# RWKV-7 blocks of a hybrid decoder step: next block's operands and last block's group norm moved beside the block's inverse

## The chip, the cores and the metric

One Trainium2 chip, one of its cores. The metric is the device time of one execution in microseconds (us), lower is better. Blocks are counted from 0.

## The reference

One layer of a decoder, on a prompt of 1024 tokens and 8 single-token samples that share all weights (width 1024). The layer projects the normed input, runs three groups of heads in parallel (HGRN2, Mamba-2, RWKV-7), mixes them with an output projection and ends with a SwiGLU feed-forward part. Everything is float32. What matters here is the RWKV-7 group, four heads of 64:

```
S_t = S_{t-1} diag(exp(w_t)) + (S_{t-1} (-kk_t)) (kk_t * a_t)^T + v_t k_t^T     # state, value x key, per head
o_t = S_t r_t
o   = (o - mean(o)) * rsqrt(var(o) + 64e-5) * ln_g + ln_b      # group norm over a head's 64 values
o   = o + sum(r * k * r_k) * v                                  # the bonus
o   = o * g                                                     # g: a low-rank gate
```

r, k, v, w, a and g come from the projected row and the row before it (token shift).

## The kernel before

**Stages.** The kernel has a start (conditioning, first norm), then a first phase that projects the input and runs RWKV-7, a second phase with HGRN2 and Mamba-2, and the feed-forward part. Phases are divided by barriers (`end_phase`). This document is about the first phase. Each engine has an instruction queue of its own that runs in order, and they meet at semaphores.

**Dense work.** A projection is cut into units of 128 output columns, and a unit into three quanta of 344 tokens. A quantum is 24 matmuls (`dense`, L1209; for each of 8 contraction tiles three products, since float32 is split in a high and a low part: L1249 to L1251). Two PSUM banks take turns, so a quantum can start only when the quantum two before it has been brought out (`bring_out`, on ScalarE). Weights come in by DMA; ScalarE casts the high part (L1804) and GpSimd subtracts for the low part (L1010), one unit ahead. For the 18 quanta of kind `xbc` ScalarE copies into a staging buffer (L1836), VectorE runs a 4-tap convolution on it (`conv`, L2246: L2261, L2263 twice, L2264, and on the third quantum of a unit five small ones for the samples), and GpSimd issues a store of the result (L1023). There is one result buffer, ACC, so a convolution waits for the store of the one before it. ScalarE copies an `xbc` quantum only when VectorE has finished the convolution before it.

**RWKV-7.** The prompt goes through in 8 blocks of 128 tokens (two chunks of 64). For a block b the stages are:

- front, of the next block: `mix` (VectorE: token shift, L2519 to L2526), `lin` (ScalarE: L1959 to L1961), `lora` (TensorE: L1358, L1359), `gates` (ScalarE: sigmoids; VectorE: L2529), `rs` (ScalarE: L1975, L1979), `decays` (VectorE: L2604 to L2538), `decay` (ScalarE: three exponentials into EB, ENB and BM, L2020 to L2022; VectorE: ten operations that make the operands AR, BK and VZ, L2616 to L2622, and the bonus input, L2542, L2544);
- `turn` (TensorE: transposes of AR and BK, the products of L1386 and L1392, the transpose of VZ, the bonus sum L1399; ScalarE: copies L2026, L2029; VectorE: masks and the first level of the inverse, L2630 to L2642, and the bonus, L2647);
- `inv1` to `inv5`, the levels of a triangular inverse: TensorE L1408, ScalarE copies (L2032), TensorE L1415 and L1417, VectorE puts the result into X and Y (L2652, L2654);
- `fold`: TensorE L1426, L1431 and L1438, with copies by ScalarE (L2035, L2037) and by VectorE (L2658);
- `seq0`, `seq1`, a chunk each: TensorE L1454, VectorE adds to UV (L2665), TensorE L1463 to L1466, VectorE updates the state ST (L2670, and L2673, which reads EB);
- `post`, the group norm of the block: VectorE copies the output (L2553), TensorE sums over the head (L1474), VectorE centres and squares (L2556, L2557), TensorE sums (L1474), ScalarE makes the scale (L1982, L1984), VectorE scales, adds the bonus and gates (L2559 to L2565).

**Order.** The order of all of this is one list, `PLAN1` (L762 to L804), that all engines walk, each issuing its part of an item. It is written out by hand: `turn(b)`, `mix(b+1)`, `inv1(b)`, `lin(b+1)`, `inv2(b)`, `lora(b+1)`, `inv3(b)`, `gates(b+1)`, `inv4(b)`, `rs(b+1)`, `inv5(b)`, `decays(b+1)`, `fold(b)`, `seq0(b)`, `seq1(b)`, `post(b)`, `decay(b+1)`. `BEHIND` says behind which items one whole dense quantum is put (`fill1`; the bringing out of the quantum before it comes behind it in the list). One further quantum per block, the spread one, is cut in eight pieces (`piece`, L1257: three matmuls, L1271 to L1273), which TensorE runs ahead of its waits in `fold`, `seq0`, `seq1` and `post`; the bringing out of the quantum before the spread one comes in the list only behind `post`. After the 8 blocks `rw_final` transposes the final states.

**Buffers that tie stages.** OS and OSQ lie in the memory of BK, BON is ENB and RSV is EB; so `decay(b+1)` waits for the last step of `post(b)` (L2019), and `turn(b+1)` on TensorE too (L1379).

Of the kernel before, what the change touches and what calls it, by code (L numbers as in the profile page):

```python
# [80 lines left out]
for _name, _n in ROWS1 + ROWS2:  # L81
# [9 lines left out]
RW_DVE = ['masked', 'inv0', 'inv1', 'inv2', 'inv3', 'inv4', 'inv5', 'W1', 'U0', 'S0', 'U1', 'S1', 'o', 'centred', 'out']  # L91
RW_PE = ['turned', 'A', 'N', 'vturned', 'P1', 'XY1', 'P2', 'XY2', 'P3', 'XY3', 'P4', 'XY4', 'P5', 'XY5', 'T1',
         'PT', 'W1', 'U0', 'S0', 'U1', 'S1', 'mean', 'var']
RW_ACT = ['turned', 'vturned', 'P1', 'P2', 'P3', 'P4', 'P5', 'T1', 'PT', 'var']
# [51 lines left out]
def kernel_program(nc, ins, outs):  # L146
# [86 lines left out]
    with ctx:  # L233
# [340 lines left out]
        rw_act = sem("rw_act")  # L574
        smp_dve = sem("smp_dve")
# [210 lines left out]
        for item in rw_list:  # L786
# [397 lines left out]
        def _(pe):  # L1184
# [179 lines left out]
            def rw(stage, b):  # L1364
# [6 lines left out]
                B0, B1, B2, B3 = BK8[4:8]  # L1371
                if stage == 'lora':
# [3 lines left out]
                elif stage == 'turn':  # L1376
                    pe.wait_ge(rwf_dve, step(RWF_DVE, 'operands', b))
                    if b:
                        pe.wait_ge(rw_dve, step(RW_DVE, 'out', b - 1))  # L1379
# [8 lines left out]
                    last.then_inc(rw_pe, 1)  # L1388
                    pe.wait_ge(*A('turned'))
# [79 lines left out]
                elif stage == 'post':  # L1469
                    rw_norm_sums(BLK, V, rw_pe)  # L1470
# [1601 lines left out]
```

## Time and profile before

| | us |
|---|---|
| median of 3 runs | 1969.73 |
| lowest, highest | 1968.95, 1971.1 |
| profiled execution | 1966.37 |
| its span, first to last instruction | 1964.6 |

The span and what lies around it make up the profiled execution's time; the rows are from that execution. Engines: PE is TensorE, PEld its weight loads, DVE is VectorE, ACT is ScalarE, POOL is GpSimd, SP the queue that issues most loads. A time in a row is counted from the start of the span. A row of the stretches view gives a stretch's bounds and its length, then the busy time, with the number of instructions that touch the stretch, of PE, PEld, DVE, ACT and POOL, then the granted TensorE clock as a share of 2.4 GHz, the share of the DMA engines' time and GB/s. A row of the waits view says who waited for whom: us in total, times, longest.

### The profile page before, as it was taken

The numbers are of one execution on the slowest core, as the hardware profiler recorded it, in microseconds if no ns is written. First come the engines' busy times: TensorE is split into PE (matmuls) and PEld (weight loads), VectorE is DVE, ScalarE is ACT, GpSimd is POOL, SyncE is SP. The second block draws the span as 40 slices with busy tenths as digits, with TensorE's granted clock in tenths as the row PEclk, the third lists the DMA queues.
The fourth block names the chain that finished last, engine by engine and source line by source line (L and its number), as shares of the span: only waits on it lengthen the run. The fifth ranks groups of instructions, "written<-read, shape, count | busy, mean of one in ns | idle before, by whom it ended". The sixth has DMA issues, their size and how long they took to land.

```text
span 1964.6 us, 32180 instructions
## 1 busy us (share of the span) xinstructions
PE 1658.0 (84%) x13599; PEld 1496.1 (76%) x13599; DVE 977.4 (50%) x2112; ACT 588.8 (30%) x1055; POOL 255.6 (13%) x333
## 2 busy tenths in 40 slices
PE   4898988878888446678798878999969999999995
PEld 2898777767777323347687777998969999999995
DVE  5414534775544157667666635455553332433334
ACT  2313323322332132132343424434332222221222
POOL 3501000211010212013233340000000000000000
PEclk9898999889899657578898998999979999999998
DMA  7110000110110144342122242434312232221311
GB/s 296 44 54 22 23 23 20 46 39 27 44 45 30 39 170 146 119 125 65 41 68 60 66 144 70 118 109 121 120 48 76 59 89 63 86 74 56 93 48 54
DMA packets 199302, 149.23 MB, mean 76 GB/s; under 512 B 6479, under 2 KB 187200, under 8 KB 198136
## 3 DMA queue, kind: packets, MB, share of 16 engines
q1 hardware_dynamic: 188482, 120.67, 20.4%
q0 software_dynamic: 7728, 23.27, 3.4%
q10 hardware_dynamic: 2950, 3.24, 0.5%
q8 instruction: 108, 1.77, 0.4%
q14 instruction: 34, 0.28, 0.1%
HBM read 134.03 MB, written 13.18 MB: 75 GB/s over the span
## 4 chain that ended last, share of the span: by engine, by line
PE 67%; DVE 20%; ACT 6%; issue 3%; DMA 2%; POOL 0%; SPq 0%; POOLq 0%; DVEq 0%; ACTq 0%
PE bank L1249 17%; PE bank L1250 16%; PE bank L1251 16%; PE bank L1188 3%; ACT WHI L1804 1%; PE bank L1631 1%; PE bank L1632 1%; PE bank L1408 1%; PE bank L1415 1%; PE bank L1386 1%; PE bank L1463 1%; PE bank L1417 1%; PE bank L1464 1%; PE bank L1358 1%; PE bank L1563 1%
## 5 line engine op out<-in xcount | busy, mean ns | idle before, releaser
L1249 PE MATMUL bank<-HBH,WHI 128*128 128x328 f32 (+1 forms) x832 | 262.0, 315 | 14.2 <-DVE HBL L2360 10.1
L2243 DVE TENSOR_TENSOR WLO<-RAW,WHI 128x1024 fp32r<-128x1024 f32 (+4 forms) x149 | 152.3, 1025 | 235.4 <-ACT WHI L1804 234.8
L1804 ACT CAST WHI<-RAW 128x1024 fp32r<-128x1024 f32 (+4 forms) x210 | 187.9, 898 | 245.2 <-PE bank L1251 235.6
L1250 PE MATMUL bank<-HBL,WHI 128*128 128x328 f32 (+1 forms) x832 | 260.5, 313 | 0.0
L1251 PE MATMUL bank<-HBH,WLO 128*128 128x328 f32 (+1 forms) x832 | 259.6, 312 | 0.0
L1249 PE MATMUL bank<-HHI,WHI 128*128 128x344 f32 x568 | 190.8, 336 | 22.4 <-ACT STG L1836 9.6
L1010 POOL TENSOR_TENSOR WLO<-RAW,WHI 128x1024 fp32r<-128x1024 f32 (+1 forms) x61 | 131.5, 2158 | 477.6 <-ACT WHI L1804 477.6
L1250 PE MATMUL bank<-HLO,WHI 128*128 128x344 f32 x568 | 184.1, 324 | 0.0
L1251 PE MATMUL bank<-HHI,WLO 128*128 128x344 f32 x568 | 184.0, 324 | 0.0
L1249 PEld LDWEIGHTS bank<-HBH,WHI 128*128 128x128 f32 x832 | 157.9, 190 | 15.9 <-issue 15.6
L1251 PEld LDWEIGHTS bank<-HBH,WLO 128*128 128x128 f32 x832 | 158.1, 190 | 0.0
L1250 PEld LDWEIGHTS bank<-HBL,WHI 128*128 128x128 f32 x832 | 157.9, 190 | 0.2
L1249 PE MATMUL bank<-HAH,WHI 128*128 128x384 f32 x416 | 146.9, 353 | 11.1 <-DVE HAL L2420 6.2
L1251 PE MATMUL bank<-HAH,WLO 128*128 128x384 f32 x416 | 143.0, 344 | 0.8 <-issue 0.8
L1250 PE MATMUL bank<-HAL,WHI 128*128 128x384 f32 x416 | 143.4, 345 | 0.0
L1249 PEld LDWEIGHTS bank<-HHI,WHI 128*128 128x128 f32 x568 | 109.5, 193 | 28.7 <-ACT STG L1836 12.4
L1249 PE MATMUL bank<-GBH,WHI 128*128 128x320 f32 (+1 forms) x352 | 110.0, 313 | 0.0
L1250 PEld LDWEIGHTS bank<-HLO,WHI 128*128 128x128 f32 x568 | 109.4, 193 | 0.4
L1251 PE MATMUL bank<-GBH,WLO 128*128 128x320 f32 (+1 forms) x352 | 109.5, 311 | 0.0
L1250 PE MATMUL bank<-GBL,WHI 128*128 128x320 f32 (+1 forms) x352 | 109.3, 311 | 0.0
L1251 PEld LDWEIGHTS bank<-HHI,WLO 128*128 128x128 f32 x568 | 109.1, 192 | 0.0
L1176 POOL DMA_DIRECT2D out<-OT x8 | 4.3, 542 | 769.3 <-DVE OT L3052 540.7
(560 smaller groups left out, 3219.9 us busy)
## 6 DMA issues: line engine op xcount, KB each, us to landing
RAW<-in_w_gate SPq DMA_DIRECT2D x44, 512.0 KB, 3.9
RAW<-in_w_up SPq DMA_DIRECT2D x44, 512.0 KB, 3.9
RAW<-in_w_ada SPq DMA_DIRECT2D x32, 512.0 KB, 4.1
RAW<-in_w_in SPq DMA_DIRECT2D x26, 512.0 KB, 3.8
ADAW<-in_w_ada SPq DMA_DIRECT2D x8, 1024.0 KB, 19.8
RAW<-in_w_out SPq DMA_DIRECT2D x16, 512.0 KB, 4.4
RAW<-in_w_down SPq DMA_DIRECT2D x32, 256.0 KB, 2.8
RAW<-in_w_down SPq DMA_DIRECT2D x16, 384.0 KB, 3.5
```

Source lines behind the costliest of these rows:

```text
L1010: g.tensor_tensor(wlo[:, 0:nk, :], RAW[u % NRAW][:, 0:nk, :], whi[:, 0:nk, :].bitcast(F32), ALU.subtract).then_inc(w_lo, 1)
L1188: return nc.tensor.transpose(out, in_, ident[0:n, 0:n])
L1249: mm(bank[:, 0:w], whi[:, k, :], hi_k, start=(k == 0), stop=False)
L1250: mm(bank[:, 0:w], whi[:, k, :], lo_k, start=False, stop=False)
L1251: last = mm(bank[:, 0:w], wlo[:, k, :], hi_k, start=False, stop=(k == nk - 1))
L1358: mm(BK8[2 + v // 2][:, o:o + w], WL[:, j * P:(j + 1) * P], la[:, v, 0:w], start=True, stop=True)
L1386: last = mm(bank[:, jc * P:(jc + 1) * P], BK[HP[hp], jc, :, :].rearrange("p s t -> p (s t)"), AR[HP[hp], jc, :, :].rearrange("p s t -> p ( ...
L1408: last = mm(B0[HP[hp], jc * 64:jc * 64 + 64], AM[HP[hp], hp, jc, 64 * hp:64 * hp + 64], X[HP[hp], jc, :], start=True, stop=True)
L1415: mm(B1[HP[hp], jc * 64:jc * 64 + 64], Y[HP[hp], jc, :], PS[HP[hp], jc, :], start=True, stop=True)
L1417: last = mm(B3[HP[hp], jc * 64:jc * 64 + 64], PS[HP[hp], jc, :], Y[HP[hp], jc, :], start=True, stop=True)
L1804: a.copy(w_split(i)[0][:, 0:nk, :], RAW[u % NRAW][:, 0:nk, :]).then_inc(w_hi, 1)
L2243: v.tensor_tensor(wlo[:, 0:nk, :], RAW[u % NRAW][:, 0:nk, :], whi[:, 0:nk, :].bitcast(F32), ALU.subtract).then_inc(w_lo, 1)
```

## The change

- The list is written anew. `turn` is cut into `turn1` (up to the products of L1386) and `turn2`; `post` into `o`, `mean`, `var` and `out`. The copy of the output (L2553) moves into `seq1`, ahead of the state update. `mean`, `var` and `out` of block b-1 stand in block b: behind `turn1`, behind `turn2` and its dense quantum, and behind `inv1`. `decays(b+1)` moves ahead of `inv5(b)` and `decay(b+1)` behind it, ahead of `fold(b)`.
- The whole quanta stand behind `turn2`, `lin`, `gates`, `rs`, `decay` and `o`. `o` on TensorE only runs what is left of the spread quantum.
- EB, AR and BON exist twice, in turn by block; the second ones, and OS, lie in the columns 0 to 255 of PR, the projected rows, that the blocks before have read. RSV is RS. The squares go to the MIX columns of the block's output.
- The waits follow: `decay(b)` on ScalarE waits for the state update of block b-2, `turn1(b)` on TensorE for the output copy and the state update of b-1, `gates(b)` for `out(b-2)`. The group norm has semaphores of its own. The head sums go to bank 3, not banks 4 and 5.

```diff
@@ -765,12 +773,14 @@
         rw_list = [('rw_' + n, 0) for n in ('mix', 'lin', 'lora', 'gates', 'rs', 'decays', 'decay')]
         for b in range(NB):
-            for n, front in (('turn', 'mix'), ('inv1', 'lin'), ('inv2', 'lora'), ('inv3', 'gates'), ('inv4', 'rs'),
-                             ('inv5', 'decays'), ('fold', None), ('seq0', None), ('seq1', None), ('post', 'decay')):
-                rw_list.append(('rw_' + n, b))
-                if front and b + 1 < NB:
-                    rw_list.append(('rw_' + front, b + 1))
-        BEHIND = {'turn': 1, 'lin': 1, 'gates': 1, 'inv4': 1, 'post': 1, 'decay': 1}
+            for n, at in (('turn1', b), ('mean', b - 1), ('turn2', b), ('var', b - 1), ('mix', b + 1), ('inv1', b),
+                          ('out', b - 1), ('lin', b + 1), ('inv2', b), ('lora', b + 1), ('inv3', b), ('gates', b + 1),
+                          ('inv4', b), ('rs', b + 1), ('decays', b + 1), ('inv5', b), ('decay', b + 1), ('fold', b),
+                          ('seq0', b), ('seq1', b), ('o', b)):
+                if 0 <= at < NB:
+                    rw_list.append(('rw_' + n, at))
+        rw_list += [('rw_' + n, NB - 1) for n in ('mean', 'var', 'out')]
+        BEHIND = {'turn2': 1, 'lin': 1, 'gates': 1, 'rs': 1, 'decay': 1, 'o': 1}
...
-        OS = Region(bk_at, p1.at).t("OS", [P, 2, BLK])
-        OSQ = Region(bk_at + 8 * BLK, p1.at).t("OSQ", [P, 2, BLK])
-        BON, RSV = ENB, EB
+        RSV = RS
+        AR2 = [AR[:, :, :, :], PR[:, 3:7, 0:BLK].rearrange("p c (s t) -> p c s t", s=2)]
+        BON2 = [PR[:, 0:2, 0:BLK], PR[:, 2:4, BLK:2 * BLK]]
+        EB2 = [EB[:, :, :], PR[:, 0:2, BLK:2 * BLK]]
+        OS = PR[:, 4:6, BLK:2 * BLK]
...
-                elif stage == 'turn':
+                elif stage == 'turn1':
                     pe.wait_ge(rwf_dve, step(RWF_DVE, 'operands', b))
                     if b:
-                        pe.wait_ge(rw_dve, step(RW_DVE, 'out', b - 1))
+                        pe.wait_ge(rwp_dve, step(RWP_DVE, 'o', b - 1))
+                        pe.wait_ge(rw_dve, step(RW_DVE, 'S1', b - 1))
...
-                elif stage == 'post':
-                    rw_norm_sums(BLK, V, rw_pe)
+                elif stage == 'o':
+                    while part[1] < KT:
+                        piece()
+                elif stage == 'mean':
+                    pe.wait_ge(*VP('o'))
+                    head_sums(BK8[3][:, 0:2 * BLK], OS, BLK).then_inc(rwp_pe, 1)
+                elif stage == 'var':
+                    pe.wait_ge(*VP('centred'))
+                    head_sums(BK8[3][:, 2 * BLK:4 * BLK], MIX[:, 6:8, b * BLK:(b + 1) * BLK], BLK).then_inc(rwp_pe, 1)
...
                 elif stage == 'decay':
                     act.wait_ge(*F('decays'))
-                    if b:
-                        act.wait_ge(rw_dve, step(RW_DVE, 'out', b - 1))
-                    a.activation(EB[:, :, :], BB[:, :, :], ACT.Exp)
+                    if b >= 2:
+                        act.wait_ge(rw_dve, step(RW_DVE, 'S1', b - 2))
+                    a.activation(EB2[b % 2], BB[:, :, :], ACT.Exp)
...
                     dve.wait_ge(*T_(f'S{c}'))
+                    if c == 1:
+                        v.tensor_copy(OS, two(B3, BLK)).then_inc(rwp_dve, 1)
...
+                elif stage == 'mean':
+                    dve.wait_ge(rwp_pe, step(RWP_PE, 'mean', b))
+                    dve.wait_ge(rwp_dve, step(RWP_DVE, 'o', b))
+                    link(v.scalar_tensor_tensor(OS, two(BK8[3], BLK), -1.0 / 64, OS, ALU.mult, ALU.add))
+                    v.tensor_tensor(MO, OS, OS, ALU.mult).then_inc(rwp_dve, 1)
+                elif stage == 'out':
+                    dve.wait_ge(rwp_act, step(RWP_ACT, 'var', b))
+                    link(v.tensor_tensor(OS, OS, RSV[:, :, :], ALU.mult))
+                    for j in range(2):
+                        last = v.tensor_scalar(OS[:, j, :], OS[:, j, :], par('rw_ln_g', j), par('rw_ln_b', j), ALU.mult,
+                                               ALU.add)
+                    link(last)
+                    link(v.tensor_tensor(OS, OS, BON, ALU.add))
+                    v.tensor_tensor(MO, OS, GT2[b % 2][:, :, :], ALU.mult).then_inc(rwp_dve, 1)
```

## Rows read from the trace of the kernel before

**Rows 1.** The page's first part: busy time, share of the span, instructions of each engine.

```profile
PE 1658.0 (84%) x13599; PEld 1496.1 (76%) x13599; DVE 977.4 (50%) x2112; ACT 588.8 (30%) x1055; POOL 255.6 (13%) x333
```

**Rows 2.** Stretches view, each from one block's `turn` to the next, blocks 0 to 7.

```profile
173.28:235.01 61.73, 56.08 (x569) 48.88 (x569) 28.88 (x64) 18.66 (x38) 8.12 (x3) 0.94 0.07 18
235.01:292.98 57.97, 52.43 (x569) 45.64 (x569) 26.68 (x64) 17.60 (x37) 4.83 (x2) 1.00 0.10 28
292.98:356.64 63.66, 52.70 (x569) 45.65 (x569) 35.01 (x89) 17.61 (x37) 7.01 (x6) 0.99 0.09 29
356.64:426.23 69.59, 56.84 (x569) 49.28 (x569) 49.69 (x113) 20.38 (x42) 10.96 (x10) 0.92 0.13 39
426.23:497.29 71.06, 58.80 (x569) 50.89 (x569) 47.34 (x118) 19.52 (x41) 8.61 (x9) 0.88 0.12 38
497.29:558.40 61.11, 55.95 (x568) 49.03 (x569) 28.50 (x69) 19.61 (x41) 4.78 (x2) 0.93 0.12 37
558.40:620.80 62.40, 55.54 (x584) 48.90 (x583) 29.89 (x76) 21.37 (x51) 4.92 (x2) 0.97 0.12 39
620.80:668.30 47.50, 32.98 (x437) 27.19 (x436) 13.57 (x36) 10.83 (x20) 0.00 (x0) 0.83 0.03 12
```

**Rows 3.** Waits view, TensorE, 235 to 293 us (block 1).

```profile
PE bank L1249 <- ACT MIX L1833: 1.3, 1, 1.3
PE bank L1188 <- DVE VZ L2622: 0.9, 2, 0.5
PE bank L1474 <- DVE OSQ L2557: 0.6, 1, 0.6
...
PE bank L1474 <- DVE OS L2553: 0.4, 1, 0.4
```

**Rows 4.** Waits for the operands: 166 to 176, 357 to 427, 427 to 498 us.

```profile
PE bank L1188 <- DVE VZ L2622: 4.6, 1, 4.6
...
PE bank L1188 <- DVE VZ L2622: 10.0, 2, 6.0
...
PE bank L1188 <- DVE VZ L2622: 5.3, 1, 5.3
```

**Rows 5.** Stretches at a granted clock of 0.50: first and last of four; the phase's end.

```profile
170.90:181.10 10.20, 7.82 (x47) 6.96 (x48) 5.93 (x18) 1.77 (x4) 0.00 (x0) 0.50 0.01 2
...
495.20:505.40 10.20, 8.11 (x48) 7.26 (x49) 5.92 (x17) 2.01 (x4) 0.00 (x0) 0.50 0.09 35
...
652.20:668.30 16.10, 8.31 (x44) 5.37 (x44) 4.79 (x14) 2.51 (x4) 0.00 (x0) 0.50 0.03 11
```

**Rows 6.** Stretches view, one piece of work each.

```profile
239.30:243.10 3.80, 3.80 (x27) 3.59 (x25) 3.65 (x8) 0.61 (x2) 0.00 (x0) 1.00 0.02 4
267.80:272.50 4.70, 4.67 (x72) 3.52 (x68) 4.24 (x12) 0.67 (x2) 0.00 (x0) 1.00 0.00 0
268.30:271.70 3.40, 3.40 (x64) 2.61 (x62) 3.23 (x10) 0.67 (x2) 0.00 (x0) 1.00 0.00 0
289.60:293.00 3.40, 2.99 (x20) 2.71 (x19) 3.32 (x11) 0.34 (x2) 0.00 (x0) 1.00 0.50 145
371.00:375.40 4.40, 4.08 (x27) 3.76 (x24) 4.23 (x8) 1.15 (x5) 0.56 (x1) 1.00 0.12 44
413.30:415.60 2.30, 2.30 (x16) 2.12 (x14) 2.15 (x6) 0.00 (x0) 0.00 (x0) 1.00 0.00 0
391.20:394.80 3.60, 3.13 (x45) 2.71 (x44) 3.28 (x10) 0.38 (x2) 0.00 (x0) 1.00 0.53 146
410.30:411.30 1.00, 0.02 (x1) 0.00 (x0) 0.00 (x0) 0.91 (x3) 0.00 (x0) 1.00 0.00 0
411.30:413.30 2.00, 1.63 (x10) 1.63 (x11) 1.88 (x6) 0.32 (x1) 0.00 (x0) 1.00 0.00 0
```

**Rows 7.** Timeline of VectorE, end of block 3.

```profile
418.19 0.46 DVE L2261 TENSOR_SCALAR ACC<-STG,PAR 128x344 f32<-128x344 f32 x1 [2.46 <-DMA xbd<-ACC]
...
421.07 2.90 DVE L2619 TENSOR_TENSOR BK<-SG,ENB 64x256 f32<-64x256 f32 x1
```

More of the change, by code:

```diff
@@ L90 @@
 RWF_ACT = ['lora_in', 'gates', 'rs', 'exps']
-RW_DVE = ['masked', 'inv0', 'inv1', 'inv2', 'inv3', 'inv4', 'inv5', 'W1', 'U0', 'S0', 'U1', 'S1', 'o', 'centred', 'out']
+RW_DVE = ['masked', 'inv0', 'inv1', 'inv2', 'inv3', 'inv4', 'inv5', 'W1', 'U0', 'S0', 'U1', 'S1']
 RW_PE = ['turned', 'A', 'N', 'vturned', 'P1', 'XY1', 'P2', 'XY2', 'P3', 'XY3', 'P4', 'XY4', 'P5', 'XY5', 'T1',
-         'PT', 'W1', 'U0', 'S0', 'U1', 'S1', 'mean', 'var']
-RW_ACT = ['turned', 'vturned', 'P1', 'P2', 'P3', 'P4', 'P5', 'T1', 'PT', 'var']
+         'PT', 'W1', 'U0', 'S0', 'U1', 'S1']
+RW_ACT = ['turned', 'vturned', 'P1', 'P2', 'P3', 'P4', 'P5', 'T1', 'PT']
+RWP_DVE = ['o', 'centred', 'out']
+RWP_PE = ['mean', 'var']
+RWP_ACT = ['var']
 HGF_DVE = ['nabs', 'logf', 'diffs', 'factors']
@@ L791, in kernel_program @@
             PLAN1.append(item)
-            if item[0] == 'rw_post' and spread[-1:] == [left[0] - 1 if left else QP1 - 1]:
+            if item[0] == 'rw_o' and spread[-1:] == [left[0] - 1 if left else QP1 - 1]:
                 PLAN1.append(('ev', spread[-1] - 1))
@@ L1493, in rw_final @@
             def rw_final():
-                pe.wait_ge(rw_dve, step(RW_DVE, 'out', NB - 1))
+                pe.wait_ge(rwp_dve, step(RWP_DVE, 'out', NB - 1))
                 pe.wait_ge(*rws_at('dve')('clamped'))
@@ L2007, in rw @@
                     act.wait_ge(rwf_pe, step(RWF_PE, 'lora', b))
+                    if b >= 2:
+                        act.wait_ge(rwp_dve, step(RWP_DVE, 'out', b - 2))
                     gates(BLK, GT2[b % 2]).then_inc(rwf_act, 1)
@@ L2017, in rw @@
                     act.wait_ge(*F('decays'))
[L2018 to L2020 removed]
+                    if b >= 2:
+                        act.wait_ge(rw_dve, step(RW_DVE, 'S1', b - 2))
+                    a.activation(EB2[b % 2], BB[:, :, :], ACT.Exp)
                     a.activation(ENB[:, :, :], BB[:, :, :], ACT.Exp, scale=-1.0)
                     a.activation(BM[:, :, :], BM[:, :, :], ACT.Exp).then_inc(rwf_act, 1)
[L2023 removed]
+                elif stage == 'turn1':
                     act.wait_ge(*T_('turned'))
@@ L2037, in rw @@
                     a.copy(PTS[:, :, :].rearrange("p c t -> p (c t)"), BK8[6][:, 0:256]).then_inc(rw_act, 1)
-                elif stage == 'post':
-                    act.wait_ge(*T_('var'))
-                    var_scale(BLK).then_inc(rw_act, 1)
+                elif stage == 'var':
+                    act.wait_ge(rwp_pe, step(RWP_PE, 'var', b))
+                    var_scale(BLK).then_inc(rwp_act, 1)
             for what, arg in PLAN1:
@@ L2548, in two @@
                 return bank[:, 0:2 * BLK].rearrange("p (j t) -> p j t", j=2)[:, :, 0:w]
-            def rw_post(w, V, T_, A, s, cols, o0, gt):
-                o = OS[:, :, 0:w]
-                v.tensor_copy(o, o0).then_inc(s, 1)
-                dve.wait_ge(*V('o'))
-                dve.wait_ge(*T_('mean'))
-                link(v.scalar_tensor_tensor(o, two(BK8[4], w), -1.0 / 64, o, ALU.mult, ALU.add))
-                v.tensor_tensor(OSQ[:, :, 0:w], o, o, ALU.mult).then_inc(s, 1)
-                dve.wait_ge(*A('var'))
-                link(v.tensor_tensor(o, o, RSV[:, :, 0:w], ALU.mult))
-                for j in range(2):
-                    last = v.tensor_scalar(OS[:, j, 0:w], OS[:, j, 0:w], par('rw_ln_g', j), par('rw_ln_b', j), ALU.mult,
-                                           ALU.add)
-                link(last)
-                link(v.tensor_tensor(o, o, BON[:, :, 0:w], ALU.add))
-                v.tensor_tensor(MIX[:, 6:8, cols], o, gt[:, :, 0:w], ALU.mult).then_inc(s, 1)
             def rw(stage, b):
@@ L2626, in rw @@
                     rw_bonus_in(BLK, KK).then_inc(rwf_dve, 1)
-                elif stage == 'turn':
+                elif stage == 'turn1':
                     dve.wait_ge(*T_('A'))
@@ L2646, in rw @@
                     dve.wait_ge(rwf_pe, step(RWF_PE, 'bonus', b))
-                    link(v.tensor_tensor(BON[:, :, :], two(BK8[2], BLK), MX[:, 4:6, :], ALU.mult))
+                    link(v.tensor_tensor(BON, two(BK8[2], BLK), MX[:, 4:6, :], ALU.mult))
                 elif stage[:3] == 'inv':
```

28 lines of the change are left out of this document (15 added, 13 removed).

## The prediction

> **What bounds the kernel now.** The page comes first [rows 1]: TensorE is busy for 84% of the span, but that is a mean over phases. The change touches the first phase alone, so the second view is the stretches view of that phase, cut at each block's `turn` [rows 2]. It shows three kinds of blocks. Block 1 takes 58.0 us with TensorE busy for 52.4 at the full clock (2.4 GHz). Blocks 0 and 5 take 61.7 and 61.1 at a granted clock of 0.94 and 0.93. Blocks 2, 3 and 4, those of the 18 convolutions, take 63.7, 69.6 and 71.1, with VectorE busy for 35 to 50 us instead of 27. In all of them TensorE sets the length: its own work fills most of a block, and what is left is its waits. The third view is therefore TensorE's waits.
>
> In block 1 [rows 3] the waits at the block's boundary are 1.3 us for ScalarE, which stands in the group norm's scale before it brings out a quantum, 0.6 and 0.4 in the two head sums, and 0.5 for VectorE's operands (the row with two waits of 0.4 to 0.5, one at either end of the stretch): 2.8 us. The list shows the same in the other blocks. The wait for the operands is much longer in some places [rows 4]: 4.6 us ahead of block 0, 4.0 and 6.0 ahead of blocks 3 and 4 (the row's 10.0 in two), 5.3 ahead of block 5. There the convolutions stand ahead of the operands on VectorE; the one at 418.19 waited 2.46 us for the store of the one before, and one operand took 2.90 us instead of 0.4 while GpSimd subtracted weights [rows 7]. Last, with each of these four waits begin 10.2 us at half the clock, 1.2 GHz [rows 5].
>
> **What goes.** (1) The boundary's 2.8 us in blocks 0 to 6: with `mean` and `var` behind work of the next block, TensorE finds OS and its square long ready; ScalarE has no scale to make ahead of the bringing out; `turn1` waits for the state update, which ends during the pieces and the whole quantum of 3.8 us, the first of [rows 6]. 7 x 2.8 = 19.6 us.
>
> (2) The rest of the long operand waits, 3.5, 5.5 and 4.8 us over the 0.5 counted in (1): 13.8 us. The operands are now made before `fold`, half a block early.
>
> (3) Half clock. A stretch of 10.2 us costs what block 0 has over block 1, 61.7 - 58.0 = 3.7 us [rows 2]; from below it costs nothing (TensorE would have waited), from above 5.1 (half of it). I take 3.7, since it is measured on like blocks. With the waits ahead of them gone, four stretches go: 14.8 us. The one ahead of block 0 goes because a whole quantum moves behind `rs(0)` and fills 3.8 of the 4.6 us.
>
> (4) That quantum is missing in block 7 behind `inv4`: 3.8 us less there, but the 0.9 that VectorE needs for a level is no longer covered. `mean(6)` and `var(6)` add two head sums of 0.4, and the scale (0.9 us on ScalarE [rows 6]) stands ahead of the copy in `inv1`, 0.4 more than the products beside it cover. 3.8 - 0.9 - 0.8 - 0.4 = 1.7 us gained. `out(6)`, 1.9 us, fits beside the 2.3 us of the next level. The same 0.4 in blocks 1 to 6 is within what I round.
>
> **What comes.** (5) Each queue the moved work passes. On VectorE `decays(b+1)` (3.4 us) now stands ahead of the fifth level's result, and the ten operands (3.4) with the bonus input (0.9) ahead of the copy in `fold`, which the first update of UV needs, and for that TensorE waits. From the fifth level's products to that wait TensorE has the moved quantum (3.8) and the fold with its pieces (4.7): 8.5 us of cover [rows 6]. VectorE needs in that time: exponentials 1.2 (three of 0.4), operands 3.4, bonus 0.9, copy 0.4, together 6 us. So blocks 0, 1, 5 and 6 have no new wait. In blocks 2 to 4 a convolution stands in between: 2.3 us, or 3.6 with the samples [rows 6]; with the 2.5 us of a weight subtraction beside it [rows 7] VectorE is late by 0 to 3.6 us; I take 2.5. Then, in a convolution block, VectorE comes out of `seq1` with two convolutions and the wait for a store between them (2.3 + 2.5 + 3.6), then mask, mean, first level, a third convolution and `mix` (4.4), and reaches the first level's result some 1 us after TensorE wants it; `out` (1.9) and the next convolution make the second level some 1.5 late. Together 5 us in block 3, which has seven convolutions, and 3.5 each in blocks 2 and 4: 12 us. From below it is 0, from above three times 3.6 + 1 + 4.2 = 26 (the 4.2: the 1.5 with a subtraction of weights on top).
>
> Nothing else has a price: no instruction is added or dropped but waits, ScalarE loads the same tables (`var` still comes behind `rs`), the loads and stores keep their number and their order on GpSimd and SP, each store is issued as its convolution ends, and the operands in PR are as many elements as before. The waits on blocks b-2 are met a block earlier.
>
> **Sum.** 19.6 + 13.8 + 14.8 + 1.7 - 12 = 37.9; I take off 0.9 for the chance that a new wait brings a half clock back: 37. The phase ends at a barrier, so what it gains the end gains. Against the profiled execution, 1966.4 - 37 = 1929.4; the median of the runs is 3.4 above it, so **1932.7**.
>
> [...] In these rows a half clock stretch follows a wait of 4 us and more each time, and block 0 shows its price. [...]
>
> **Rivals.** A, **VectorE bounds blocks 2 to 4**: they keep their operand waits as waits in the levels and the fold, and their half clocks. For it speaks that VectorE is busy for 50 of 70 us in block 3 [rows 2] and idles where it must wait for TensorE; against it that the 20 us left are spread over the block. Terms (1), (4) and block 0's 3.7 remain: 25 us, 1944.7. Chance 0.20.
>
> B, **the half clock comes back elsewhere**: the new waits of 1 to 3 us, or block 7's levels without a dense quantum, pull the clock down as often as before. For it: the phase's end is at half clock from 652.2 on, once dense work is out [rows 5]. Gain 37 - 14.8 = 22.2: 1947.5. [...] Chance 0.12.
>
> C, **no new waits**: VectorE hides (5). 49.9 us gained: 1920. Chance 0.10.
>
> D, **slower**: the wait for the first update of UV appears in every block, since the operands are ahead of the copy. It decides from 6 us a block on, with a half clock after each (3.7): 7 x 9.7 = 68 against the 50 of C, 1988. For that VectorE's 6 us would have to be 14.5; with convolution, store wait and subtraction all on top they are 14.6 (6.0 + 3.6 + 2.5 + 2.5), but only in three blocks. Chance 0.04.
>
> E, **no change**: the list still chains the blocks through the state and the gaps only move; 1969.7. Against it, the boundary's waits are on ready data now. Chance 0.03.
>
> The forecast keeps 0.51; its own range is 1926 to 1940. With A, B and C the range is 1919 to 1949, which leaves out D, E and some tails. About 0.2% (4 us) is what a measurement of this kernel tells from no change: faster 0.93, same 0.03, slower 0.04.
>
> **What would show it.** In the profile after: the blocks' stretches at about 55 us for 0, 1 and 5 and 59 to 62 for 2 to 4; no wait for VZ over 1 us; no wait at L1474's two sums but the last block's; a granted clock of 1.00 in the stretches ahead of blocks 3 to 5; and new waits of TensorE for UV and for Y in blocks 2 to 4, 12 us in all. The prediction is wrong if blocks 2 to 4 stay above 65 us, if a wait for UV shows in blocks 1 or 5, or if the phases behind the barrier change their length by more than 3 us.

## The result, and the profile after

| | before | after |
|---|---|---|
| median, us | 1969.34 | 1948.28 |
| lowest, highest | 1961.49, 1971.1 | 1941.99, 1952.96 |
| profiled execution, its span | 1966.37, 1964.6 | 1952.96, 1951.1 |

Both columns are of four executions each (the median at the head of this document was of three). The ratio of the times is 0.9899, with an interval of 0.9859 to 0.9938: the changed kernel is about 20 us faster (12 to 28 by the interval), where 37 were forecast. The time of 1948 lies outside the forecast's own range, 1926 to 1940; it lies inside the wider one that takes in the rivals, 1919 to 1949, at its slow end. The profiled execution is the slowest of the four that the changed kernel had. Of all executions in this document one is left out of the ratios, one of experiment 3 that took 2385.05 us at a mean granted clock of 0.63.

The page's first part, after, then its row of the granted clock in 40 slices:

```profile
PE 1664.2 (85%) x13599; PEld 1504.8 (77%) x13599; DVE 977.9 (50%) x2112; ACT 587.9 (30%) x1055; POOL 256.1 (13%) x333
...
PEclk9898999987999567568899998999979999999998
```

The work is the same as in [rows 1], in the same numbers of instructions. The stretches view, cut at the same event of each block (the first transpose of `turn1`), blocks 0 to 7, and in a last row the whole first phase from 153 us on; the columns are those of [rows 2]:

```profile
175.50:232.80 57.30, 54.80 (x565) 48.89 (x566) 22.96 (x59) 16.72 (x35) 4.73 (x2) 0.92 0.09 23
232.80:287.00 54.20, 51.56 (x569) 45.65 (x568) 28.75 (x63) 17.39 (x37) 4.97 (x2) 1.00 0.08 21
287.00:351.50 64.50, 57.30 (x570) 50.11 (x569) 40.11 (x95) 18.74 (x38) 9.62 (x8) 0.89 0.10 31
351.50:417.00 65.50, 57.14 (x571) 49.84 (x569) 46.66 (x117) 19.54 (x41) 6.79 (x10) 0.90 0.11 34
417.00:488.50 71.50, 59.10 (x570) 51.94 (x568) 45.73 (x106) 19.23 (x41) 10.45 (x9) 0.86 0.15 45
488.50:542.80 54.30, 51.67 (x571) 45.73 (x570) 29.80 (x67) 20.11 (x42) 7.54 (x3) 1.00 0.14 43
542.80:603.40 60.60, 56.35 (x583) 50.38 (x582) 27.56 (x74) 19.91 (x50) 2.38 (x1) 0.94 0.12 39
603.40:650.20 46.80, 32.19 (x417) 25.79 (x415) 16.11 (x43) 11.35 (x21) 0.00 (x0) 0.77 0.02 9
153.00:650.20 497.20, 438.73 (x4532) 386.29 (x4530) 271.82 (x653) 154.40 (x327) 51.36 (x35) 0.91 0.11 32
```

Against [rows 2] the blocks 0, 1 and 5 are 4.4, 3.8 and 6.8 us shorter. The three convolution blocks are only 2.8 us shorter between them: 64.5, 65.5 and 71.5 where they took 63.7, 69.6 and 71.1, at a granted clock of 0.89, 0.90 and 0.86 where it was 0.99, 0.92 and 0.88. The phase ends at 650.2 instead of 668.3, so 18.1 us are gained by the barrier: 20.3 in the blocks, less 2.2 by which block 0 starts later (175.5 instead of 173.3). Behind the barrier this execution takes 1300.9 us where that of before takes 1296.3, with the same code. In the experiments below the same code takes 1294.3 to 1301.6, so these 4.6 us are within its scatter.

TensorE's waits after, in block 1 (232.8 to 287 us, the first two rows) and in blocks 2 to 4 (287 to 488.5):

```profile
PE bank L1431 <- ACT PS L2049: 2.1, 4, 0.7
PE bank L1433 <- ACT PS L2049: 0.5, 1, 0.5
```

```profile
PE bank L1479 <- DVE UV L2669: 11.6, 3, 4.5
PE bank L1431 <- ACT PS L2049: 6.4, 12, 0.7
PE bank L1424 <- DVE Y L2658: 6.3, 3, 4.3
PE bank L1281 <- ACT STG L1850: 2.2, 2, 1.1
PE bank L1433 <- ACT PS L2049: 1.4, 3, 0.5
```

The same view of the kernel before, in its blocks 2 to 4 (293 to 497.3 us):

```profile
PE bank L1188 <- DVE VZ L2622: 15.6, 4, 6.0
PE bank L1249 <- ACT STG L1836: 6.9, 6, 1.8
...
PE bank L1426 <- DVE Y L2654: 1.5, 1, 1.5
...
PE bank L1408 <- DVE Y L2654: 1.1, 1, 1.1
PE bank L1463 <- DVE UV L2665: 0.9, 2, 0.5
```

Block 1 keeps only the waits of its levels: all that [rows 3] shows is gone. Of the waits of [rows 4] there is only the one ahead of block 0, 3.0 us. In the convolution blocks the operands' 15.6 us are gone and the staging buffer's fell by 4.7, but the first update of UV is now waited for once per block, 3.5, 3.6 and 4.5 us: 11.6 where 0.9 stood, and Y for 6.3 where 2.6 stood. These are 14.4 us of new waits, and the clock falls behind each of the three UV waits. Stretches at half clock, after: ahead of block 0, at the UV wait of blocks 2, 3 and 4, and the phase's end:

```profile
174.50:184.70 10.20, 9.15 (x51) 8.30 (x52) 5.87 (x16) 2.01 (x4) 0.00 (x0) 0.50 0.16 46
334.90:348.60 13.70, 13.70 (x72) 11.09 (x71) 4.27 (x12) 1.05 (x1) 0.00 (x0) 0.50 0.03 9
399.80:413.50 13.70, 13.42 (x70) 10.68 (x71) 3.46 (x11) 0.62 (x1) 0.04 (x1) 0.50 0.03 13
471.40:485.10 13.70, 13.63 (x71) 10.90 (x72) 2.18 (x8) 0.41 (x1) 0.00 (x0) 0.50 0.07 27
...
628.50:650.20 21.70, 13.70 (x107) 9.76 (x99) 5.90 (x17) 4.54 (x7) 0.00 (x0) 0.50 0.02 9
```

Blocks 0 to 6 also have two stretches of 6.8 us, one in block 4 and one in block 6. Together that is 64.9 us at half clock, against 51.2 before (four stretches of 10.2, one of 6.8, one of 3.4). The half clock at the phase's end begins 21.7 us ahead of the barrier, where it was 16.1.

Who makes UV late is seen in the timeline of VectorE in block 2, around `fold`:

```profile
330.49 0.48 DVE L2561 TENSOR_SCALAR KK<-KK,PAR 128x128 f32<-128x128 f32 x2
...
331.03 0.46 DVE L2278 TENSOR_SCALAR ACC<-STG,PAR 128x344 f32<-128x344 f32 x1
...
332.74 0.58 DVE L2281 SCALAR_TENSOR_TENSOR ACC<-STG,PAR,ACC 128x344 f32<-128x344 f32 x1
333.24 0.42 DVE L2662 COPY PS<-bank 128x256 f32<-128x256 f32 x1
333.76 0.59 DVE L2669 TENSOR_TENSOR UV<-bank,PS 64x128 f32<-64x128 f32 x2
```

Between the bonus input (L2561) and the copy that UV needs (L2662) stands one convolution, 331.0 to 333.2: the bringing out of the quantum before the spread one comes in the list ahead of `fold`. Before the change that bringing out stood behind `post`.

### The profile page after: what moved, and what is told of

It is laid out like the page before. It is cut to its first block, busy times and chain, and to the rows that moved or that the text cites. A ratio compares the mean times of both kernels' runs of the same rounds, so it can differ in the third digit from the quotient of the medians.

```text
span 1951.1 us, 32185 instructions
## 1 busy us (share of the span) xinstructions
PE 1664.2 (85%) x13599; PEld 1504.8 (77%) x13599; DVE 977.9 (50%) x2112; ACT 587.9 (30%) x1055; POOL 256.1 (13%) x333
## 4 chain that ended last, share of the span: by engine, by line
PE 68%; DVE 19%; ACT 6%; issue 3%; DMA 3%; POOL 0%; SPq 0%; POOLq 0%; DVEq 0%; ACTq 0%
PE bank L1259 17%; PE bank L1260 16%; PE bank L1261 16%; PE bank L1198 3%; PE bank L1645 1%; PE bank L1646 1%; ACT WHI L1818 1%; PE bank L1479 1%; PE bank L1480 1%; PE bank L1431 1%; DVE ACC L2280 1%; PE bank L1424 1%; PE bank L1433 1%; PE bank L1577 1%; PE bank L1281 1%
## 5 line engine op out<-in xcount | busy, mean ns | idle before, releaser
L1259 PE MATMUL bank<-HHI,WHI 128*128 128x344 f32 x568 | 191.1, 336 | 11.1 <-DVE HLO L2473 7.0
```

Source lines behind the costliest of these rows:

```text
L1259: mm(bank[:, 0:w], whi[:, k, :], hi_k, start=(k == 0), stop=False)
```

## The experiments

The theory after the result: the expected gain was earned at the boundaries and given back in blocks 2 to 4, by one convolution ahead of the copy in `fold` and by the half clock that its wait brings. The rival: VectorE has too much work in these blocks, wherever it stands. Each ratio below is to the kernel before, run on the same chip; 12 kernels ran. A table of where the first phase ends in each of them stands behind the last.

**1. The wait filled.** Changed kernel, blocks 2 to 4: 21 matmuls whose result nobody reads run ahead of the first UV wait, about as long as the wait.

```diff
                     piece()
+                    if c == 0 and b in (2, 3, 4):
+                        u_ = QUANTA[part[0]][0]
+                        for i in range(7):
+                            for _ in range(3):
+                                mm(BK8[2][:, 0:CH], w_split(SIDX[u_])[0][:, 7, :], HHI[:, i, 0:CH], start=True,
+                                   stop=True)
                     pe.wait_ge(*V(f'U{c}'))
```

> The changed kernel with 21 extra matmuls of 344 columns (results unused) on TensorE ahead of its wait for the first update of UV, in blocks 2, 3 and 4; nothing else. They take the place of the 3.5, 3.6 and 4.5 us in which TensorE waits there. Theory 1 (the wait costs little by itself, the half clock that comes with it costs most): the wait is gone, the granted clock is 1.00 through seq0 and seq1 of these blocks, and each is 5 to 6.8 us shorter (half of the 13.7 us stretch), the kernel 15 to 20 us faster than the changed one (1948). Theory 2 (VectorE's queue sets the length of these blocks): the blocks keep their 64.5, 65.5 and 71.5 us within 2, whatever the clock does.

Measured: 1942.19 us, ratio 0.9865 (0.9845 to 0.9885). Stretches view, blocks 2, 3 and 4:

```profile
287.70:346.90 59.20, 55.24 (x591) 49.03 (x590) 39.92 (x94) 18.74 (x38) 8.17 (x8) 1.00 0.10 31
346.90:408.70 61.80, 55.29 (x591) 48.96 (x590) 46.77 (x117) 19.18 (x40) 7.57 (x8) 1.00 0.12 38
408.70:476.20 67.50, 59.37 (x590) 53.04 (x589) 46.19 (x108) 19.87 (x42) 11.05 (x10) 0.92 0.15 48
```

TensorE runs 63 matmuls more and the three blocks are 13.0 us shorter (5.3, 3.7, 4.0), at a clock of 1.00, 1.00 and 0.92. The filled waits give nothing back by themselves, since TensorE is now busy in them, and the waits for Y stay (6.7 us). So a half clock stretch of 13.7 us behind a UV wait costs about 4.3 us, an estimate: block 4 also has 10.2 us at half clock at its waits for Y, where it had 6.8. The expectation, 5 to 6.8 us a block and 15 to 20 us in all, is missed but for block 2. In the medians it is only 6 us, and the two intervals overlap: the changed kernel's own executions lie 11 us apart, and the profiled one is the slowest. The 13.0 us thus rest on the traces of the blocks; those of the changed kernel come again within 0.1 us in experiment 6.

**2. The convolution moved alone.** Changed kernel; VectorE holds the bringing out that stands directly ahead of the spread quantum (the one ahead of `fold`) and does it in `seq0`, behind the second half of the first UV update. TensorE, ScalarE and GpSimd keep their order.

```diff
+            held = []
...
                     last.then_inc(rw_dve, 1)
+                    while held:
+                        bring_out(held.pop(0))
                     dve.wait_ge(*T_(f'S{c}'))
...
+                elif what == 'ev' and PLAN1[at + 1][0] == 'spread' and UNITS[QUANTA[arg][0]][0] == 'xbc':
+                    held.append(arg)
```

> The changed kernel with one move on VectorE alone: the convolution that stands between the operands and the fold's copy in blocks 2 to 4 runs after the first update of UV, while TensorE makes the products of seq0. Theory 1: the wait for UV falls from 3.5 to 4.5 us to under 1.5, the half clock stretches of 13.7 us in seq0 go, blocks 2 to 4 are 8 to 10 us shorter each, the kernel 20 to 28 us faster than the changed one: 1920 to 1928. Theory 2: the convolution is late elsewhere (first state update, first level of the next inverse), and the blocks are at most 3 us shorter each.

Measured: 1932.66 us, ratio 0.9818 (0.9798 to 0.9838), clear of the changed kernel's interval. That is the forecast's 37 us but for one, by one convolution per block put behind three operations of VectorE, which last 1.1 us. Stretches view, blocks 2 to 4, then the timeline of VectorE in block 2:

```profile
284.90:341.70 56.80, 51.87 (x569) 45.69 (x568) 39.98 (x94) 18.74 (x38) 8.11 (x8) 1.00 0.11 32
341.70:405.20 63.50, 57.58 (x570) 50.51 (x568) 46.92 (x117) 19.67 (x41) 8.29 (x10) 0.89 0.12 37
405.20:472.00 66.80, 56.65 (x571) 50.29 (x568) 45.82 (x106) 19.24 (x41) 10.41 (x9) 0.90 0.16 49
```

```profile
328.75 0.42 DVE L2664 COPY PS<-bank 128x256 f32<-128x256 f32 x1
329.27 0.59 DVE L2671 TENSOR_TENSOR UV<-bank,PS 64x128 f32<-64x128 f32 x2
...
330.02 0.46 DVE L2278 TENSOR_SCALAR ACC<-STG,PAR 128x344 f32<-128x344 f32 x1
```

UV waits in blocks 2 to 4 fall from 11.6 to 3.1 us. VectorE's busy time in block 2 is the same as after the change (39.98 us against 40.11), and the block is 7.7 us shorter. So the order, not the amount, held this block. In blocks 3 and 4 it did less: they are only 2.0 and 4.7 us shorter, each still with 13.7 us at half clock (10.2 and 3.4; 6.8 twice). The expectation, 8 to 10 us for each block and 1920 to 1928 in all, is met nearly in block 2 alone. What TensorE still waits for in block 4 is Y, 5.5 us with 4.3 in one wait.

**3 and 4. One half of the change each.** Experiment 3 leaves the operands where they were, 4 puts the group norm's parts together at the block's end, on the changed kernel's buffers and semaphores.

```diff
-                          ('inv4', b), ('rs', b + 1), ('decays', b + 1), ('inv5', b), ('decay', b + 1), ('fold', b),
-                          ('seq0', b), ('seq1', b), ('o', b)):
+                          ('inv4', b), ('rs', b + 1), ('inv5', b), ('decays', b + 1), ('fold', b),
+                          ('seq0', b), ('seq1', b), ('o', b), ('decay', b + 1)):
...
-        BEHIND = {'turn2': 1, 'lin': 1, 'gates': 1, 'rs': 1, 'decay': 1, 'o': 1}
+        BEHIND = {'turn2': 1, 'lin': 1, 'gates': 1, 'inv4': 1, 'decay': 1, 'o': 1}
```

> The changed kernel with the group norm moved but the operands where they were: decays behind inv5, decay behind o. Theory 1 by the waits: the boundary waits of 2.8 us go in blocks 0 to 6; the waits for the operands ahead of blocks 3 to 5 (4.0, 6.0, 5.3) shrink by the 4 us in which VectorE stood in the group norm, with at most one of the half clocks left; no wait for UV. 1935 to 1945, faster than the changed kernel. Theory 2: blocks 2 to 4 stay at 64 us and more: 1948 to 1955.

```diff
-            for n, at in (('turn1', b), ('mean', b - 1), ('turn2', b), ('var', b - 1), ('mix', b + 1), ('inv1', b),
-                          ('out', b - 1), ('lin', b + 1), ('inv2', b), ('lora', b + 1), ('inv3', b), ('gates', b + 1),
+            for n, at in (('turn1', b), ('turn2', b), ('mix', b + 1), ('inv1', b),
+                          ('lin', b + 1), ('inv2', b), ('lora', b + 1), ('inv3', b), ('gates', b + 1),
...
-                          ('seq0', b), ('seq1', b), ('o', b)):
+                          ('seq0', b), ('seq1', b), ('o', b), ('mean', b), ('var', b), ('out', b)):
...
```

> The changed kernel with the operands moved but mean, var and out right behind o of the same block. TensorE waits about 1 us for the squares per block and ScalarE stands in the scale ahead of the next bringing out: 1 to 2 us per block more than in the changed kernel, 1955 to 1962. The waits for UV and their half clocks stay as in the changed kernel. If it is as fast as the changed kernel, the group norm's move was worth nothing.

Measured: 3 takes 1946.86 us as the median of all four executions and 1943.52 as that of the three in the ratio, 0.9881 (0.9853 to 0.9908); 4 takes 1955.77, ratio 0.9938 (0.9915 to 0.9961). The expectation for 4 came true. That for 3 came true in the time at best: its waits for the operands hardly shrank and keep their half clocks. The group norm alone is worth 23 us and the operands alone 12, but both together 20, not told apart from the first: in the changed kernel's order the second half adds nothing that can be told. The waits view says why, 3 from 285.3 and 4 from 285.5 us, to the end of block 4:

```profile
PE bank L1198 <- DVE VZ L2625: 9.3, 2, 5.3
...
PE bank L1479 <- DVE UV L2669: 0.9, 2, 0.5
```

```profile
PE bank L1478 <- DVE UV L2668: 11.6, 3, 4.5
PE bank L1496 <- DVE MIX L2684: 9.0, 3, 4.7
```

In 3 the long operand waits stay, 4.0 and 5.3 us here and a third of 4.6 at the very end of block 4, with their half clocks, and UV is on time. Its blocks 0 to 6 are 23.8 us shorter than before, at the same 51.2 us of half clock: that is what term (1) was worth. In 4 the UV waits are the 11.6 of the changed kernel, with half clocks of 13.7 us and more, and the squares of the group norm are waited for besides.

**5. Two result buffers.** Experiment 2, and ACC twice, so that a convolution no longer waits for the store just before it (ENB moves into T2's columns for the room).

```diff
-        ENB = p1.t("ENB", [P, 2, BLK])
+        ENB = T2
...
-        ACC = [p1.t(f"ACC{i}", [P, CH]) for i in range(1)]
+        ACC = [p1.t(f"ACC{i}", [P, CH]) for i in range(2)]
...
-                if r:
-                    dve.wait_ge(acc_out, 16 * r)
-                acc = ACC[0]
+                if r >= 2:
+                    dve.wait_ge(acc_out[r % 2], 16 * (r // 2))
+                acc = ACC[r % 2]
```

> The kernel of e2_conv_in_shadow (1932.7) with two result buffers for the convolutions in place of one, so that a convolution waits for the store before the last one. If VectorE's queue is what is left in blocks 3 and 4 (its store waits of 2.5 to 3.7 us stand ahead of the mask and of the first level; TensorE waits 1.4 and 5.5 us for Y there), these waits fall under 2 us in all, with one or two half clocks fewer, and the kernel is 6 to 12 us faster than e2: 1921 to 1927. If these blocks are bound by TensorE now, it is within 2 us of e2.

Measured: 1932.8 us, ratio 0.9806 (0.9788 to 0.9824), the same as 2 and not 6 to 12 us less, as expected if VectorE's queue held what was left. Block 3 is 5.9 us shorter, and the stretch of 10.2 us at half clock that 2 has there is gone; block 4 is 2.3 longer, with 6.8 us more at half clock, and block 0 1.2 longer, with 3.4 more. The store wait held block 3, but taking it away gained the phase nothing.

**6. The weight subtraction away from block 0's operands.** Changed kernel. With one more quantum ahead of it, the quantum behind `decay(0)` is now the first of a unit, and the weight subtraction for the next unit comes with it; here it comes behind `turn1(0)`.

```diff
...
-                    PLAN1.extend([('split', i) for i in splits_at.get(q, []) if SPLIT[i] < N1])
+                    todo = [('split', i) for i in splits_at.get(q, []) if SPLIT[i] < N1]
+                    if PLAN1[-1] == ('rw_decay', 0):
+                        later.extend(todo)
+                    else:
+                        PLAN1.extend(todo)
...
             PLAN1.append(item)
+            if item == ('rw_turn1', 0):
+                PLAN1.extend(later)
```

> The changed kernel (1948.3) with one weight split moved: the cast and GpSimd's subtraction that stand beside the operands of block 0 come behind turn1(0). The operands end at 173.3 instead of 175.5 us, TensorE's wait for them falls from 3.0 to 0.9 us, and if a wait of 3 us is what brings the half clock at 174 us, that stretch goes as well and block 0 takes 54 instead of 57 us: 4 to 6 us less to the end of block 0, about 1943. If the clock falls anyway, 2 us.

Measured: 1943.56 us, ratio 0.9859 (0.984 to 0.9878), as expected. First the timeline rows of the changed kernel, of GpSimd and of VectorE, then that of this one:

```profile
170.51 2.50 POOL L1020 TENSOR_TENSOR WLO<-RAW,WHI 128x1024 fp32r<-128x1024 f32 x1 [7.97 <-ACT WHI L1818]
...
170.70 2.59 DVE L2622 TENSOR_TENSOR BK<-SG,ENB 64x256 f32<-64x256 f32 x1
173.22 0.41 DVE L2624 TENSOR_TENSOR BK<-KP,ENB 64x256 f32<-64x256 f32 x1
```

```profile
171.54 0.41 DVE L2630 TENSOR_TENSOR BK<-SG,ENB 64x256 f32<-64x256 f32 x1
```

The subtraction now runs from 177.4 on. One operand takes 2.59 us beside it and 0.41 without. The wait ahead of block 0 falls from 3.0 to 0.9, its half clock goes, and block 0 ends 5.5 us earlier, at 227.3 instead of 232.8:

```profile
174.20:227.30 53.10, 50.63 (x565) 45.17 (x566) 24.25 (x59) 17.65 (x36) 7.11 (x3) 1.00 0.12 31
```

Blocks 2 to 4 repeat the changed kernel's 64.5, 65.5 and 71.6 us and its three stretches of 13.7 us.

**7. The kernel before, its operand waits filled.** This measures the price in term (3): matmuls without use in place of the waits ahead of blocks 0, 3, 4 and 5.

```diff
                 elif stage == 'turn':
+                    for i in range({0: 28, 3: 24, 4: 36, 5: 32}.get(b, 0)):
+                        mm(BK8[2][:, 0:CH], HHI[:, 7, 0:P], HHI[:, i % 8, 0:CH], start=True, stop=True)
```

> The kernel before with extra matmuls of 344 columns (results unused) on TensorE in place of its waits for the operands ahead of blocks 0, 3, 4 and 5 (28, 24, 36 and 32 of 0.157 us for 4.6, 4.0, 6.0 and 5.3 us). It gives the price of the half clock alone. By the prediction's term 3 four stretches of 10.2 us go, at 3.7 us each: 15 us faster than before, 1955; by its upper bound 5.1 each, 20 us. If the half clock comes from somewhere else, no gain.

Measured: 1963.99 us, ratio 0.9967 (0.9953 to 0.9981): 6 us, a miss for the price. The time at half clock in the blocks falls by 20.5 us (51.2 to 30.7), yet the phase ends only 1.4 us earlier. Blocks 0 and 3:

```profile
172.90:231.00 58.10, 52.46 (x568) 45.71 (x568) 28.41 (x63) 18.66 (x38) 7.45 (x3) 1.00 0.07 19
352.70:427.80 75.10, 64.06 (x604) 55.80 (x604) 50.04 (x112) 20.39 (x42) 11.16 (x10) 0.91 0.12 36
```

Block 0 is 3.6 us shorter, which is the price that I had taken. Block 3 is 5.5 us longer than in [rows 2]: with TensorE faster at its start, a wait of 3.0 us for Y appears in the levels, and a stretch of 10.2 us at half clock begins in its middle, at 399.3. It begins 3.9 us earlier than in the kernel before and ends 1.6 us later, still with a wait of 2.1 us for its operands: here VectorE's queue set the end of the block, as rival A says. Block 6, which was not touched, is 3.0 us longer, with 10.2 us at half clock where it had 3.4.

**8. All three repairs.** Experiment 5 and 6 together.

> The kernels of e5 and e6 together: the convolution in the shadow, two result buffers, and block 0's weight split off its operands. By the sum of parts 2 to 6 us faster than e5, 1917 to 1923, with no wait of TensorE over 3 us in blocks 0 to 6 and at most two half clock stretches there.

Measured: 1924.76 us, ratio 0.9766 (0.9751 to 0.978), 2 us above the expected range, with five stretches at half clock in blocks 0 to 6 where at most two were expected. Block 0 keeps its 53.1. Block 2 is 60.9 us here and 56.8 in experiment 5, with the same list from there on. Stretches view, here and there:

```profile
279.60:340.50 60.90, 56.05 (x571) 49.15 (x570) 42.05 (x95) 18.73 (x38) 9.51 (x8) 0.92 0.11 33
```

```profile
287.60:344.40 56.80, 51.88 (x569) 45.67 (x568) 40.65 (x95) 18.74 (x38) 8.12 (x8) 1.00 0.11 32
```

The one has a stretch of 10.2 us at half clock, the other none. It costs 4.1 us.

**9 and 10. Less work for VectorE.** The changed kernel and the kernel before, both with three of the four taps of the prompt's convolution left out (so that its result is not the full convolution): a convolution is some 1.6 us shorter.

```diff
-                for j in range(1, 3):
-                    link(v.scalar_tensor_tensor(acc[:, 0:n], s[:, j:j + n], w[j], acc[:, 0:n], ALU.mult, ALU.add))
-                last = v.scalar_tensor_tensor(acc[:, 0:n], s[:, 3:3 + n], w[3], acc[:, 0:n], ALU.mult, ALU.add)
+                last = v.scalar_tensor_tensor(acc[:, 0:4], s[:, 3:7], w[3], acc[:, 0:4], ALU.mult, ALU.add)
```

> The changed kernel with three of the four taps of each convolution left out for the prompt's tokens (so its conv outputs are not the reference's): 0.7 us on VectorE per convolution in place of 2.3, the stores and all else kept. If the convolutions on VectorE are what blocks 2 to 4 lost against the forecast, these blocks come to 54 to 58 us (64.5, 65.5 and 71.5 in the changed kernel), with no wait for UV over 1.5 us and no 13.7 us stretch at half clock; the kernel takes 1915 to 1922. If the blocks are slow for another reason, they stay above 62.

> The kernel before with the same three taps left out. Beside e9_after_one_tap it gives what the change is worth where VectorE has room: by terms 1 to 4 of the prediction 3.8 us a block in seven blocks and what half clocks go, 27 to 35 us between the two. If the change is worth 20 us here too, the convolutions are not what held it back.

Measured: 1929.86 (0.98, interval 0.978 to 0.9819) and 1944.32 (0.9873, interval 0.9853 to 0.9893); both expectations missed. With less work on VectorE the change brings 14.5 us, not more than with all of it. Block 3 of 9, then of 10, and the UV wait of 9 in that block (385 to 402 us):

```profile
349.20:410.00 60.80, 57.18 (x571) 50.42 (x570) 36.40 (x103) 19.37 (x41) 8.60 (x9) 0.89 0.12 39
```

```profile
353.40:417.50 64.10, 57.15 (x569) 50.14 (x569) 39.08 (x99) 20.30 (x42) 11.04 (x10) 0.92 0.12 39
```

```profile
PE bank L1479 <- DVE UV L2667: 1.1, 1, 1.1
```

The UV waits of 9 are 1.8, 1.1 and 1.8 us, and each still has its stretch of 13.7 us at half clock. So a convolution cut short in the same place shortens the wait but leaves the clock as it was. Against the rival, VectorE is busy for only 36 of 61 us there. For the rival, the amount of VectorE's work does count, with the change and without it: by the end of the first phase 9 is 18 us ahead of the changed kernel (blocks 2 to 4 at 61.3, 60.8 and 61.8 us) and 10 is 22 us ahead of the kernel before. It is only not what kept the change from its forecast.

**11. The mixing later.** Experiment 8, and `mix` behind `inv1` in blocks 3 and 4, so that the first level's result comes ahead of `mix`.

```diff
-                if 0 <= at < NB:
+                if 0 <= at < NB and not (n == 'mix' and b in (3, 4)):
                     rw_list.append(('rw_' + n, at))
+                if n == 'inv1' and b in (3, 4):
+                    rw_list.append(('rw_mix', b + 1))
```

> The kernel of e8_all with mix of the next block behind inv1 instead of ahead of it in blocks 3 and 4. If TensorE's waits for Y there (up to 2.8 us) come from mix standing ahead of the first level on VectorE, they shrink and the kernel is 2 to 4 us faster than e8 (1924.8); if lora, which needs mix, is late instead, it is equal or slower.

Measured: 1921.61 us, ratio 0.9761 (0.9745 to 0.9778), the fastest of all, though not told apart from 8, so that the expected 2 to 4 us are open. Block 4 falls from 69.2 to 65.1 us, block 3 grows from 56.3 to 58.3.

**12. The group norm alone, two result buffers.** Experiment 3 with the buffers of 5 (the same edit), to see whether the operands' move is worth anything at last.

> The kernel of e3_norm_alone (group norm moved, operands not: 1946.9) with two result buffers. The waits for the operands ahead of blocks 3 to 5 (4.0, 5.3, 5.3 us) hold a store wait of 2.5 us each; without it they fall to 1.5 to 3, and if a half clock needs more than that, two of the three stretches of 10.2 us go: 1930 to 1938. If it comes to the 1924.8 of e8, the operands' move is not needed for the gain; if it stays above 1940, it is.

Measured: 1937.64 us, ratio 0.984 (0.9826 to 0.9855), just inside the expected range, though the operand waits are 4.0, 3.4 and 4.7 us and not 1.5 to 3. Against 5, which has both moves and the held convolution, it is 5 us slower (8 at the phase's end), and against 8 it is 13. In 12 no weight subtraction lies beside block 0's operands (the next one runs at 182.3), so 8 is the fair comparison; but no quantum fills the 4.6 us ahead of block 0 either. The operands' move pays, but only once the convolution is out of `fold`'s way.

**Where the first phase ends.** This leaves out the scatter behind the barrier; each value is from the one profiled execution, which for the changed kernel is its slowest and for 3 its fastest. Half clock is counted in blocks 0 to 6.

| kernel | phase's end, us | earlier than before | at half clock, us |
|---|---|---|---|
| before | 668.3 | | 51.2 |
| after | 650.2 | 18.1 | 64.9 |
| 1, wait filled | 636.7 | 31.6 | 27.3 |
| 2, convolution moved | 630.9 | 37.4 | 37.5 |
| 3, group norm alone | 644.8 | 23.5 | 51.2 |
| 4, operands alone | 655.9 | 12.4 | 64.9 |
| 5, as 2, two buffers | 630.0 | 38.3 | 37.5 |
| 6, subtraction moved | 643.7 | 24.6 | 54.6 |
| 7, before, waits filled | 666.9 | 1.4 | 30.7 |
| 8, 5 and 6 | 624.8 | 43.4 | 34.1 |
| 9, after, less VectorE work | 632.0 | 36.2 | 58.0 |
| 10, before, less VectorE work | 646.4 | 21.9 | 30.7 |
| 11, as 8, mixing later | 624.5 | 43.8 | 30.7 |
| 12, as 3, two buffers | 638.2 | 30.1 | 41.0 |

## Why the prediction was right or wrong

The direction was right, and the size about half. By the steps:

- **(1) The boundary's waits.** Right, and a little more than priced. Block 1, at full clock before and after, loses 3.8 us, not 2.8, and the group norm alone (experiment 3) takes 23.8 us out of blocks 0 to 6, not 19.6.
- **(2) The long operand waits.** Right: none is left ahead of blocks 3, 4 and 5, 13.8 us.
- **(3) Half clock.** This is the step that failed. It stood in the sum as four stretches gone, at 3.7 us each, and 0.9 us for all that might come. The price holds in block 0 (experiment 7: 3.6), and a stretch of 13.7 us in blocks 2 to 4 costs 4.3 (experiment 1). But the count does not hold: 14.8 us of gain were to come, and instead the time at half clock in the blocks rose from 51.2 to 64.9 us. I gave 0.9 us for "the chance that a new wait brings a half clock back" where I had just forecast 12 us of new waits; three stretches came at the UV waits, for 13.0 us. Near VectorE's limit a stretch taken away gives back less than its price as well (experiment 7, block 3). And the one ahead of block 0 stayed. I had said that "a whole quantum moves behind `rs(0)`" and fills the wait, but had not followed what this does on GpSimd: it makes the quantum behind `decay(0)` the first of a unit, and the weight subtraction that comes with that lands on block 0's operands. TensorE still waits 3.0 us for them, and block 0 starts 2.2 us later than before, a loss that stands nowhere in the sum. Experiment 6 prices all this at 5.5 us by the end of block 0.
- **(4) The missing quantum in block 7.** Block 7 is 0.7 us shorter, with 1.7 forecast. Its half clock begins 5.6 us earlier than before, counted from the barrier; no experiment isolates either.
- **(5) New waits.** In the places named, and nearly of the size: 14.4 us, not 12. The error lies within: UV 10.7 where three times 2.5 stood, Y 3.7 where 4.5. The convolution between operands and copy was seen, but priced as a delay only. (In the upper bound the 4.2 should be 1.5 + 2.5 = 4.0, which changes nothing.)

With the measured sizes the sum can be made again. The boundary gives 23.8 (experiment 3), term (2) 13.8, the half clocks ahead of blocks 3, 4 and 5 11.1 (three times 3.7), term (4) 0.7: 49.4 us. Less 14.4 of new waits, 13.0 of new half clock and the 2.2 us of block 0's later start it is 19.8, an estimate. The phase gained 18.1. How much the stretches ahead of the convolution blocks 3 and 4 gave back is not shown; experiment 7 lets one suspect that it was less than their price.

The rivals: A (VectorE bounds blocks 2 to 4, 1944.7) and B (the half clock comes back elsewhere, 1947.5) both describe a part, and the result of 1948 lies by them. That the time lands there is in part luck: neither rival has as its reason the one convolution in `fold`'s way. Of A, the place was right and the reason only in part: experiment 2 takes no work from VectorE and gets block 2 to 56.8 us, and 9 takes work away in place and gets no more out of the change; but less work for VectorE makes both kernels faster, and block 4 most (71.5 to 61.8 us). Of B it is mainly the first of its two reasons, the new waits, though they were of 3.5 us and more; I had given it 0.12 only. The second shows in block 7, with 5.6 us more at half clock.

The sign by which I would be wrong ("blocks 2 to 4 above 65 us") came true in two of three. So did, by its letter, the one on the phases behind the barrier (4.6 us against 3), but that is within their scatter. No UV wait shows in blocks 1 or 5, as forecast.

Without term (3) the forecast would have been rival B's 22.2, close to the 20 measured. That too would have been luck and not a better model: three stretches of the old kernel went, 11.1 us at their price, and three others came, 13.0 us.

What stays open: why a stretch at half clock appears in block 2 in experiment 8 and not in 5 with the same list and waits of some 1 us in both; what, beside the length of a wait, brings the half clock; why a stretch costs a third of its length and not the half that the expectation of experiment 1 took; and how much of the scatter of the changed kernel's executions (1941.99 to 1952.96) is such stretches, since only one of the four was profiled.

## What to carry to other kernels

When a step is moved ahead, list on every engine what now stands between it and the next consumer, and move the work with slack (here a convolution whose result only a store wants) behind the consumer: one convolution per block, put behind three short operations, was worth 16 us. Moving a quantum also shifts which one brings preparations on other queues, so look where those land. Do not book the end of a half clock stretch as a gain before having shown that no wait remains nearby; and when two edits each remove a wait, run each alone, since the gain of both (20 us) can be far less than the sum of the two (23 and 12).

## What the runs showed of the hardware

A UV wait of 1.1 us in experiment 9 came with 13.7 us at half clock, as the 3.5 to 4.5 us of the changed kernel did; a UV wait of 1.2 us in block 2 of experiment 2 came with none. Ahead of block 0 the same wait of 3.0 us for the operands came with 10.2 us at half clock in the changed kernel, with 6.8 in experiment 2 and with none in experiment 4, whose block 0 is this:

```profile
175.30:230.40 55.10, 51.66 (x568) 45.74 (x569) 23.66 (x61) 16.71 (x35) 4.72 (x2) 1.00 0.09 24
```

How long TensorE waited does not by itself say whether the clock falls. Three stretches of 13.7 us at half clock cost 13.0 us together (experiment 1), a third of their length. A product of 64x256 took 2.59 us on VectorE while GpSimd subtracted 128x1024 for 2.50 us, against 0.41 alone. An inverse block with no wait but those of its levels takes 54.2 us at full clock, with TensorE busy for 51.6.
